# Three input chunks summed behind paired modulation blocks, and x loaded on the weights' queue

## The chip, the cores and the metric

One NeuronCore of a Trainium2 chip runs one layer of a transformer-like model in one launch. TensorE (PE) multiplies, VectorE (DVE), ScalarE (ACT) and GpSimd (POOL) work on rows, SyncE (SP) issues most of the transfers. The metric is the device time of one execution in microseconds (us).

## What is computed

One layer on 256 tokens of width 2048, all in float32. A condition vector `c` is turned into six modulation vectors of 2048; with two of them the normalized input is scaled and shifted, and multiplied by `w_in` into 19 chunks of 512 columns and 20 gate columns. Four mixers (mLSTM, MoBA, retention, NSA) work on them, `w_out` brings them back, and a router with 32 experts follows.

```python
mod = jax.nn.silu(c) @ ada_w + ada_b
sh1, sc1, g1, sh2, sc2, g2 = jnp.split(mod[:, None, :], 6, axis=-1)
h = (_rms(x, norm1_g) * (1.0 + sc1) + sh1).astype(dtype)
z = h @ w_in            # chunks m_q, m_k, ..., n_q, n_kc, n_vc, n_ks, ...
...
x = x + g1 * (concatenate([y_m, y_b, y_r, y_n]) @ w_out)
h2 = (_rms(x, norm2_g) * (1.0 + sc2) + sh2).astype(dtype)
return x + g2 * hier_moe(h2, ...)
```

## The kernel before, in words

**The ring.** All weights ahead of the experts come as a stream of 94 items of 2 MB, each a half (1024 of 2048 rows) of a block of 512 columns: `ada` for modulation, `chunk` for `w_in`, `cmp`, `wout`. `weight_stream` (line 117) lists them. SP issues them in order (lines 362 to 371) into a ring of four slots; item i goes where item i-4 was, and SP waits for that one's release: `half_used` if PE reads the item, `ada_half_used` if VectorE does (`by_vector`, line 139). Since SP waits in program order, an item also waits for whatever the items ahead of it wait for.

**Modulation.** `c` goes through SiLU into `csil` (line 1151). The first eight modulation blocks (`ADA_FIRST`, the scale and the shift of the first norm, 512 columns each, in turns) are multiplied on PE: `ada_products` (line 492) does 16 products per block, 8 per half, each of 32 columns of `csil` by 512 of the weights, into four row groups of A. ACT copies A to `ada_s` (line 951), `ada_combine` (line 507) adds the four groups and turns the result into columns, and `ada_finish` (line 1165) adds the bias. With each pair of scale and shift finished, VectorE modulates four of the 16 tiles of `hT` (line 1188) and counts `h_ready`. The other 16 blocks are summed by VectorE, a 512-wide multiply and add for each tile of 128 rows (`ada_accumulate`, line 1195), and PE only combines them.

**The input.** ACT issues x and 16 small loads itself (lines 914 to 940): gains, biases, gate weights, in their given layout. PE turns the small rows into columns (`turn_rows`, line 472), and x, after its rows are normalized, into `hT` (`turn_x`, line 480; ACT copies it back at line 963).

**The chunks.** A chunk is 2 halves. For `n_kc`, `n_vc`, `m_q`, `m_k`, `r_q`, `r_k` the weights stand still and `hT` moves (line 537, 64 products of 256 columns per chunk); for the others `hT` stands still (line 545, 32 products of 512 columns). In this float32 kernel each product is two instructions. Chunks use the two halves of the PSUM buffer W in turns; ACT copies each to `Z` (line 992). The first halves of `n_kc` and `n_vc` lie within the modulation (`AFTER_ADA`, line 114): they need only half of `hT`.

**The order.** `ORDER` (lines 75 to 92) is a list of steps written out by hand, and every engine goes through its own part of each step in that order. After each chunk stand small steps ("the gap"): norms, transposes, attention scores, one `ada`. `place_sums` puts the PE part of an `ada` behind the next chunk. `extras` (line 582) is the product with the 20 gate columns, `gates` (lines 585, 1243) makes the mLSTM's gate rows, `cmp_hid` (lines 592, 1277) is NSA's compression: VectorE makes two block sums out of `n_kc` and `n_vc`, and PE multiplies each by one ring item.

Of the kernel before, what the change touches and what calls it, by code (L numbers as in the profile page):

```python
# [9 lines left out]
ALU = mybir.AluOpType  # L23
# [31 lines left out]
NX = 2 * H + 3 * H  # L55

# [3 lines left out]
for _n, _w in (('ident', P), ('tri', P), ('ones', P), ('sel4', P), ('iota', 32),  # L60
# [49 lines left out]
CHUNKS = [a for s, a in ORDER if s == 'chunk']  # L110
# [3 lines left out]
AFTER_ADA = {4: CHUNKS[0], 5: CHUNKS[1]}  # L114


def weight_stream():

    halves = []
    for n in range(len(ADA_FIRST)):  # L120
        halves += [('ada', n, 0), ('ada', n, 1)]
        if n in AFTER_ADA:
            halves.append(('chunk', AFTER_ADA[n], 0))
    for step, arg in ORDER:
        if step == 'chunk' and arg in AFTER_ADA.values():
            halves.append(('chunk', arg, 1))
        elif step in ('chunk', 'ada', 'cmp_hid'):
            halves += [('cmp' if step == 'cmp_hid' else step, arg, 0), ('cmp' if step == 'cmp_hid' else step, arg, 1)]
    return halves + [('wout', n, hf) for n in range(D // 512) for hf in range(2)]
# [9 lines left out]
def by_vector(item):  # L139

    return item[0] == 'ada' and item[1] >= len(ADA_FIRST)


def halves_used(i):

    v = sum(by_vector(STREAM[j]) for j in range(i))
    return i - v, v
# [22 lines left out]
    "hh_turned", "hT_ready", "y_copied", "scattered", "x_loaded", "c_loaded", "c_turned", "late_loaded", "c_tanh", "x_squared", "gains_ready",  # L170
# [37 lines left out]
def build_program(nc, a, out):  # L208
    with ExitStack() as ctx:
# [1497 lines left out]
```

## Time and profile before

| | |
|---|---|
| three timed runs | 1849.34, 1854.16, 1855.04 us; median 1854.16 |
| the profiled execution | 1856.19 us, its span 1854.4 us |
| PE busy / weight loads | 1408.7 us (76%) / 880.4 us (47%) |
| VectorE, ACT, POOL busy | 422.7 us (23%), 206.6 us (11%), 32.7 us (2%) |
| moved | 613.03 MB, mean 331 GB/s |
| mean granted clock of PE | 0.886 of full |

Busy times are sums over the span; a stage can have another limit than the mean shows. A line number names the place in the kernel before. In the timeline an entry is a group of like instructions: start, the time from its first to its last end, engine, line, operation, output and inputs, count; in square brackets the idle time of the engine ahead of it and what ended that.

### The profile page before, as it was taken

To read this page: it belongs to the slowest core of one execution; us is meant where nothing else is said; L and a number is where in the kernel's file an instruction comes from. 1 tells how busy PE (TensorE), PEld (TensorE's weight loads), DVE (VectorE), ACT (ScalarE), POOL (GpSimd) and SP (SyncE) were. 2 spreads that over 40 slices of the span, in tenths; PEclk is the share of its full clock that TensorE was granted. 3 is DMA by queue.
4 is the path that set the end of the run, shared out by engine and by line. 5 is a ranking of instruction groups with operands and counts; after the bars stand their busy time and mean duration, and the time that the engine had idled before them with its cause. 6 is when DMAs were issued, how large, how long until landed. Compare 5 with 4: busy or idle time off the path is not lost.

```text
span 1854.4 us, 28387 instructions
## 1 busy us (share of the span) xinstructions
PE 1408.7 (76%) x12911; PEld 880.4 (47%) x12911; DVE 422.7 (23%) x699; ACT 206.6 (11%) x424; POOL 32.7 (2%) x31
## 2 busy tenths in 40 slices
PE   2799999999999798997666566666665666666665
PEld 0467545585445674445353334443433434343443
DVE  0004343657354453002101001001010010100104
ACT  1100001101000010012101110111110101111011
POOL 0000000000000001002000000000000000000000
PEclk9888999999999899998887888778877888878787
DMA  8996576656864765332999999999999999999995
GB/s 311 386 374 239 196 283 248 272 229 236 317 234 179 313 245 215 139 143 92 410 427 420 422 426 392 427 421 417 427 398 428 424 415 427 416 418 426 389 428 215
DMA packets 48014, 613.03 MB, mean 331 GB/s; under 512 B 9096, under 2 KB 9776, under 8 KB 10128
## 3 DMA queue, kind: packets, MB, share of 16 engines
q1 hardware_dynamic: 41648, 601.97, 78.9%
q0 software_dynamic: 1088, 6.21, 0.9%
q10 hardware_dynamic: 5152, 2.85, 0.5%
q8 instruction: 117, 1.92, 0.4%
q14 instruction: 9, 0.07, 0.0%
HBM read 608.92 MB, written 2.10 MB: 329 GB/s over the span
## 4 chain that ended last, share of the span: by engine, by line
PE 52%; DMA 36%; DVE 6%; issue 3%; ACTq 2%; ACT 1%; POOL 0%; SPq 0%; DVEq 0%
DMA ring<-in_exp_w 32%; PE W L545 15%; PE W L537 8%; PE M L865 7%; PE W L793 6%; PE W L836 4%; DMA ring<-in_stream 4%; PE A L891 3%; PE W L824 2%; DVE ada_s L1206 2%; PE A L503 1%; DVE Z L1133 1%; ACTq L935 1%; PE A L520 1%; PE M L582 1%
## 5 line engine op out<-in xcount | busy, mean ns | idle before, releaser
L865 PE MATMUL M<-ring,Z 128*32 128x128 f32 x8192 | 321.5, 324 | 212.6 <-DMA ring<-in_exp_w 151.1
L865 PEld LDWEIGHTS M<-ring,Z 128*32 128x32 f32 x8192 | 279.5, 131 | 271.3 <-DMA ring<-in_exp_w 182.9
L545 PE MATMUL W<-ring,buf_h 128*128 128x512 f32 x768 | 333.7, 595 | 2.7 <-DMA ring<-in_stream 2.7
L545 PEld LDWEIGHTS W<-ring,buf_h 128*128 128x128 f32 x768 | 145.6, 191 | 183.1 <-issue 183.1
L891 PE MATMUL A<-ring,tmp 128*32 128x512 f32 x1024 | 157.8, 750 | 73.4 <-DMA ring<-in_exp_w 63.4
L1627 DVE SCALAR_TENSOR_TENSOR tmp<-tmp,M 128x128 f32<-128x128 f32 x32 | 9.2, 287 | 797.7 <-ACT tmp L1106 797.7
L537 PE MATMUL W<-buf_h,ring 128*128 128x256 f32 x768 | 177.9, 396 | 16.4 <-DMA ring<-in_stream 14.5
L1206 DVE SCALAR_TENSOR_TENSOR ada_s<-ring,small,ada_s 128x512 f32<-128x512 f32 x240 | 180.5, 752 | 8.5
L537 PEld LDWEIGHTS W<-buf_h,ring 128*128 128x128 f32 x768 | 152.7, 200 | 41.9 <-issue 17.5
L793 PE MATMUL W<-ring,buf_x 128*128 128x512 f32 x256 | 110.9, 593 | 1.2 <-ACT buf_x L1062 1.2
L891 PEld LDWEIGHTS A<-ring,tmp 128*32 128x32 f32 x1024 | 32.3, 123 | 166.8 <-DMA ring<-in_exp_w 95.2
L1118 ACT ACTIVATE Z<-A 32x512 f32<-32x512 f32 x128 | 75.2, 588 | 202.0 <-PE A L891 200.8
L836 PE MATMUL W<-Z,tmp 128*128 128x512 f32 x128 | 67.1, 663 | 28.1 <-DVE Z L1133 19.1
L793 PEld LDWEIGHTS W<-ring,buf_x 128*128 128x128 f32 x256 | 48.3, 190 | 60.3 <-issue 58.8
L824 PEld LDWEIGHTS W<-tmp,buf_x 128*128 128x128 f32 x576 | 66.4, 195 | 10.5 <-issue 8.7
L824 PE MATMUL W<-tmp,buf_x 128*128 128x128 f32 x576 | 68.1, 280 | 1.7 <-DVE tmp L1133 1.7
L1106 ACT ACTIVATE tmp<-M 128x128 f32<-128x128 f32 x32 | 8.9, 277 | 517.6 <-PE M L865 517.6
L992 ACT ACTIVATE Z<-W 128x1024 f32<-128x1024 f32 x16 | 16.4, 1024 | 404.4 <-PE W L545 299.9
L503 PE MATMUL A<-ring,csil 128*32 128x512 f32 x256 | 35.3, 695 | 33.9 <-DVE csil L1151 27.0
L836 PEld LDWEIGHTS W<-Z,tmp 128*128 128x128 f32 x128 | 25.3, 207 | 64.7 <-issue 39.0
L1133 DVE TENSOR_TENSOR Z<-W,Z 128x2048 f32<-128x2048 f32 x16 | 36.7, 2291 | 68.8 <-PE W L836 68.8
L1133 DVE TENSOR_TENSOR modc<-A,cols_b 128x4 f32<-128x4 f32 x16 | 2.6, 161 | 156.1 <-PE A L520 156.1
(282 smaller groups left out, 661.2 us busy)
## 6 DMA issues: line engine op xcount, KB each, us to landing
ring<-in_exp_w SPq DMA_DIRECT2D x192, 2048.0 KB, 16.3
ring<-in_stream SPq DMA_DIRECT2D x94, 2048.0 KB, 8.6
buf_x<-in_x ACTq DMA_DIRECT2D x1, 2048.0 KB, 11.4
buf_h<-in_x POOLq DMA_DIRECT2D x1, 2048.0 KB, 13.1
out<-Z SPq DMA_DIRECT2D x2, 1024.0 KB, 3.9
g1b<-in_ada_b POOLq DMA_DIRECT2D x1, 1024.0 KB, 12.3
g2b<-in_ada_b POOLq DMA_DIRECT2D x1, 1024.0 KB, 16.5
consts<-in_consts POOLq DMA_DIRECT2D x1, 1024.0 KB, 18.5
```

The lines of the kernel that those rows point to most:

```text
L503: ins = pe.matmul(A[32 * j:32 * j + 32, :], csil[:, 32 * kk:32 * kk + 32], w[:, 512 * k:512 * k + 512], start=(kk < 4), stop=(kk >= 12))
L520: ins = pe.matmul(A[:, b:b + 1], ada_s[:, b * P:(b + 1) * P], sel[:, 0:1], start=True, stop=True)
L537: ins = pe.matmul(W[:, o + h * T:o + h * T + T], w[:, 512 * k + h * P:512 * k + h * P + P], hT[:, kk, :], start=(kk == 0 and h % 2 == 0), ...
L545: ins = pe.matmul(W[:, o + tt * 512:o + tt * 512 + 512], hT[:, kk, tt * P:tt * P + P], w[:, 512 * k:512 * k + 512], start=(kk == 0), stop= ...
L793: ins = pe.matmul(W[:, o + tt * 512:o + tt * 512 + 512], YT[:, kk, tt * P:tt * P + P], w[:, 512 * k:512 * k + 512], start=(kk == 0), stop= ...
L824: ins = pe.matmul(W[:, k * P:k * P + P], xs[:, tt, k * P:k * P + P], tmp[:, 128 * tt:128 * tt + 128], start=(tt == 0), stop=(tt == 1))
L836: ins = pe.matmul(W[:, 512 * b:512 * b + 512], GT[:, tt * P:tt * P + P], ysb[:, 512 * b:512 * b + 512], start=True, stop=True)
L865: ins = pe.matmul(M[32 * c:32 * c + 32, 512 * w13:512 * w13 + 128], XT[:, kk, 32 * q:32 * q + 32], w[:, 512 * k + 128 * c:512 * k + 128 * ...
L891: ins = pe.matmul(A[32 * m:32 * m + 32, :], hTs[:, 32 * c:32 * c + 32], w[:, 2048 * c2 + 512 * m:2048 * c2 + 512 * m + 512], start=(c == 0 ...
L1118: ins = act.activation(ysb[32 * q:32 * q + 32, 512 * m:512 * m + 512], A[32 * m:32 * m + 32, :], ACT.Copy)
L1133: return dve.tensor_tensor(o, x, y, op)
L1206: ins = dve.scalar_tensor_tensor(ada_s[:], w, cs[:, kk:kk + 1], ada_s[:], ALU.mult, ALU.add)
```

## The change

It does this:

- `n_q`, `n_kc` and `n_vc` are no longer chunks of the order but "early": their weights come as eight items of 1.5 MB, each 256 rows (two tiles k) of all three. One early item stands behind each pair of `ada` items, and the last one ahead of its pair. The stream has 96 items, with the same bytes.
- The first eight modulation blocks are paired: block n has the 256 scale and the 256 shift columns for tiles 2n and 2n+1. VectorE sums its first half (`ada_rows`) into one of two buffers `ada_s`, PE multiplies its second half, VectorE adds the two, PE combines, and VectorE modulates two tiles.
- PE then adds these two tiles to `n_kc` and `n_vc` (in W), and one block later to `n_q` (in M), the one k ahead of the combine and the other behind it. The last instruction of the latter frees the early item.
- x is issued by SP behind the first two ring items. The scaling of x moves from VectorE to ACT, the mean's division to POOL. The small inputs come packed from the host in three arrays; `turn_rows` and the copies behind it are gone.
- `ORDER` begins with `extras` and `ada 8`; the gaps' steps stand one chunk later than before, from `cmp_out` on up to `b_v`. `gates` and `cmp_hid` are now in one gap; two `ada` stand behind `r_k`.

The diff, cut to its core:

```diff
-ADA_FIRST = [4, 0, 5, 1, 6, 2, 7, 3]
+N_PAIRED = 8
...
-ORDER = [('chunk', 'n_kc'), ('extras', 0), ('ada', 8),
-         ('chunk', 'n_vc'), ('gates', 0),
-         ('chunk', 'n_q'), ('cmp_hid', 0), ('norm', 'n_q'), ('ada', 9),
-         ('chunk', 'n_ks'), ('cmp_out', 0), ('turn', 'n_q'), ('norm', 'n_ks'), ('ada', 10),
...
-         ('chunk', 'm_o'), ('ada', 17),
...
-         ('chunk', 'r_q'), ('turn', 'b_k'), ('scores', 'moba'), ('ada', 22),
-         ('chunk', 'r_k'), ('turn_p', 'moba'), ('ada', 23),
+EARLY = ('n_kc', 'n_vc', 'n_q')
+ORDER = [('extras', 0), ('ada', 8),
+         ('chunk', 'n_ks'), ('gates', 0), ('cmp_hid', 0), ('norm', 'n_q'), ('ada', 9),
+         ('chunk', 'n_vs'), ('cmp_out', 0), ('turn', 'n_q'), ('norm', 'n_ks'), ('ada', 10),
...
+         ('chunk', 'm_o'), ('turn_p', 'win'), ('pv', 'win'), ('ada', 16),
...
+         ('chunk', 'r_q'), ('turn', 'b_k'), ('scores', 'moba'), ('ada', 21),
+         ('chunk', 'r_k'), ('turn_p', 'moba'), ('ada', 22), ('ada', 23),
          ('chunk', 'r_g'), ('pv', 'moba'), ('r_scores', 0), ('turn_y', 'b'), ('r_pv', 0), ('turn_y', 'r')]
...
 def weight_stream():
+    items = []
+    for n in range(N_PAIRED):
+        if n == N_PAIRED - 1:
+            items.append(('early', n, 0))
+        items += [('ada', n, 0), ('ada', n, 1)]
+        if n < N_PAIRED - 1:
+            items.append(('early', n, 0))
...
 def by_vector(item):
-    return item[0] == 'ada' and item[1] >= len(ADA_FIRST)
+    return item[0] == 'ada' and (item[1] >= N_PAIRED or item[2] == 0)
...
         def _(sp):
-            sp.dma_start(consts[:, 0:P], a['consts'][:, 0:P]).then_inc(sem["c_loaded"], 16)
-            sp.dma_start(rows[0:16, 0:P], a['c'].rearrange("o (k p) -> (o k) p", p=P)).then_inc(sem["c_loaded"], 16)
...
+                    elif STREAM[i - RING][0] == 'early':
+                        sp.wait_ge(sem["early_used"], early_halves)
...
+                n = 3072 if kind == 'early' else HALF
+                sp.dma_start(ring[i % RING][:, 0:n], a['stream'][i][:, 0:n]).then_inc(slot_full[i % RING], 16)
+                if i == 1:
+                    sp.dma_start(xs, a['x'][0].rearrange("(a p) d -> p a d", p=P)).then_inc(sem["x_loaded"], 16)
...
+            pool.tensor_scalar(rsx, ssx, 1.0 / D, EPS, ALU.mult, ALU.add).then_inc(sem["x_ms"], 1)
...
-            pool.wait_ge(sem["h_ready"], 4)
+            pool.wait_ge(sem["h_ready"], N_PAIRED)
             pool.dma_start(g1b[:], a['ada_b'][0:1, 2 * D:3 * D].to_broadcast([P, D])).then_inc(sem["late_loaded"], 16)
...
+            for n in range(N_PAIRED):
+                if n == N_PAIRED - 1:
+                    half[0] += 1
                 ada_products(n)
+                if n > 0:
+                    w = ring[early_slot[n - 1] % RING]
+                    early_plain('n_q', n - 1, 0, w, 2048)
                 ada_combine(n)
+                if n > 0:
+                    early_plain('n_q', n - 1, 1, w, 2048).then_inc(sem["early_used"], 1)
+                else:
                     turn_x()
+                    pe.wait_ge(sem["xT_copied1"], 4)
+                i = early_slot[n]
+                w = ring[i % RING]
+                pe.wait_ge(slot_full[i % RING], 16 * (i // RING + 1))
+                pe.wait_ge(sem["h_ready"], n + 1)
+                early_turned('n_kc', n, w, 0)
+                early_turned('n_vc', n, w, 1024)
...
+            w = ring[early_slot[-1] % RING]
+            early_plain('n_q', N_PAIRED - 1, 0, w, 2048)
+            early_plain('n_q', N_PAIRED - 1, 1, w, 2048).then_inc(sem["early_used"], 1)
...
         def _(act):
-            act.dma_start(xs, x0).then_inc(sem["x_loaded"], 16)
...
-            act.dma_start(wxv[:, :, 2 * H:NX], w_in[:, :,
-                    COL['n_g']:COL['n_g'] + 3 * H]).then_inc(sem["misc_loaded"], 16)
...
+            act.dma_start(cols[:], a['cols']).then_inc(sem["cols_loaded"], 16)
+            act.dma_start(consts[:, 0:N_FIRST], a['consts'][:, 0:N_FIRST]).then_inc(sem["first_loaded"], 16)
+            act.dma_start(wx, a['wx']).then_inc(sem["misc_loaded"], 16)
+            act.dma_start(w2c, a['w2c']).then_inc(sem["misc_loaded"], 16)
...
+            act.activation(xs[:, 0, :], xs[:, 0, :], ACT.Copy, scale=rsx[:, 0:1])
+            act.activation(xs[:, 1, :], xs[:, 1, :], ACT.Copy, scale=rsx[:, 1:2]).then_inc(sem["xhat_ready1"], 1)
...
         def _(dve):
+            for n in range(N_PAIRED):
+                ada_rows(n, 0, n + 1)
+                item_done(dve, 'ada', n)
+                tt_op(ada_s[n % 2][:], ada_s[n % 2][:], A[:], ALU.add).then_inc(sem["ada_added"], 1)
+                dve.wait_ge(sem["ada_summed"], n + 1)
...
+                dve.wait_ge(sem["xT_copied1"], n // 2 + 1)
+                for k in range(k0, k0 + 2):
+                    ins = dve.tensor_scalar(hT[:, k, :], hT[:, k, :], gsc[:, k:k + 1], modc[:, KT + k:KT + k + 1],
+                                            ALU.mult, ALU.add)
+                ins.then_inc(sem["h_ready"], 1)
```

`ada_rows(n, hf, last)` is the body of the old `ada_accumulate` for one half; `early_turned` and `early_plain` are the two forms of a chunk's products for one or two tiles k.

## Rows read from the trace of the kernel before

**Rows 1.** Busy time, clock share, DMA share and GB/s of two stages (us).

```profile
400.00:600.00 200.00, 197.16 (x603) 103.68 (x602) 108.96 (x171) 17.10 (x29) 4.25 (x3) 1.00 0.65 252
780.00:1854.00 1074.00, 709.13 (x10235) 454.36 (x10233) 118.53 (x230) 135.58 (x304) 11.66 (x7) 0.83 0.91 380
```

**Rows 2.** Timeline of the first 52 us: start, us, engine, line, operation.

```profile
6.60 22.79 ACTq L935 DMA_DIRECT2D PA<-in_w_in  x1
32.93 1.91 ACT L946 ACTIVATE Z<-buf_x 128x2048 f32<-128x2048 f32 x1
...
33.98 5.46 PE L503 MATMUL A<-ring,csil 128*32 128x512 f32 x32 [27.04 <-DVE csil L1151]
...
46.75 1.94 PE L489 MATMUL W<-consts,buf_x 128*128 128x128 f32 x16
...
50.06 1.94 ACT L963 ACTIVATE buf_h<-W 128x1024 f32<-128x1024 f32 x2 [0.27 <-PE W L489]
```

**Rows 3.** Timeline, what a paired step is made of.

```profile
41.48 3.64 PE L503 MATMUL A<-ring,csil 128*32 128x512 f32 x32 [0.26 <-DVE modc L1133]
...
55.23 1.05 PE L520 MATMUL A<-consts,ada_s 128*128 128x1 f32 x8 [0.72 <-ACT ada_s L951]
...
61.18 3.29 PE L503 MATMUL A<-ring,csil 128*32 128x512 f32 x16 [2.72 <-DMA ring<-in_stream]
...
75.95 17.07 PE L537 MATMUL W<-buf_h,ring 128*128 128x256 f32 x64 [2.16 <-DMA ring<-in_stream]
...
97.63 14.08 PE L537 MATMUL W<-buf_h,ring 128*128 128x256 f32 x64
...
156.05 11.78 DVE L1206 SCALAR_TENSOR_TENSOR ada_s<-ring,small,ada_s 128x512 f32<-128x512 f32 x15
...
173.00 27.20 PE L545 MATMUL W<-ring,buf_h 128*128 128x512 f32 x63
```

**Rows 4.** Ring items at line 371: issues in a window, and their time to landing.

```profile
L371 SPq DMA_DIRECT2D ring<-in_stream x1: 328/328/328, 161.6 to 161.6; - x1
...
DMA to landing us min/median/max: 7.5/7.5/7.5
...
L371 SPq DMA_DIRECT2D ring<-in_stream x2: 328/380/431, 607.2 to 607.6; - x2
...
DMA to landing us min/median/max: 9.0/11.2/13.4
```

**Rows 5.** Timeline, extras, gates, block sums, `cmp_hid` and the two chunks behind.

```profile
144.19 11.19 PE L582 MATMUL M<-PA,buf_h 128*128 128x20 f32 x64
...
172.56 0.60 PE L589 MATMUL M<-consts,zx 128*4 128x128 f32 x4
...
180.41 3.47 DVE L1133 TENSOR_TENSOR pad<-Z,cols_c 128x960 f32<-128x960 f32 x2
...
200.47 7.25 PE L598 MATMUL M<-pad,ring 128*128 128x60 f32 x64
...
217.38 29.40 PE L545 MATMUL W<-ring,buf_h 128*128 128x512 f32 x64 [2.52 <-DMA ring<-in_stream]
...
250.57 27.63 PE L545 MATMUL W<-ring,buf_h 128*128 128x512 f32 x64
```

**Rows 6.** Busy time by engine, granted clock and DMA in two stretches.

```profile
76.00:80.00 4.00, 4.00 (x10) 3.19 (x11) 0.00 (x0) 0.00 (x0) 0.00 (x0) 0.50 1.00 422
...
148.00:152.00 4.00, 4.00 (x20) 4.00 (x21) 0.00 (x0) 0.00 (x0) 0.00 (x0) 0.50 0.76 324
```

**Rows 7.** Timeline, a late ring item at `r_q`, and the way from `r_k` to `r_g`.

```profile
621.10 29.68 PE L537 MATMUL W<-buf_h,ring 128*128 128x256 f32 x128 [9.50 <-DMA ring<-in_stream]
...
684.07 1.02 PE L517 MATMUL A<-ada_s,consts 128*128 128x512 f32 x2
...
685.79 0.48 DVE L1204 TENSOR_SCALAR ada_s<-ring,small 128x512 f32<-128x512 f32 x1
...
686.62 27.70 PE L545 MATMUL W<-ring,buf_h 128*128 128x512 f32 x64 [0.22 <-DMA ring<-in_stream]
```

More of the change, by code:

```diff
@@ L109, with part_of @@
 ORDER = place_sums(ORDER)
-CHUNKS = [a for s, a in ORDER if s == 'chunk']
+CHUNKS = list(EARLY) + [a for s, a in ORDER if s == 'chunk']
 MIX_Y = {'m': 0, 'b': 1, 'r': 2, 'n': 3}
-AFTER_ADA = {4: CHUNKS[0], 5: CHUNKS[1]}
+def part_of(n):
+    return ADA_LATER[n - N_PAIRED] // 4, ADA_LATER[n - N_PAIRED] % 4
 def weight_stream():
[L119 to L123, printed above, removed]
-    for step, arg in ORDER:
[L125 to L129, printed above, removed]
+    items = []
[5 more added lines that the diff above has]
+            items.append(('early', n, 0))
+    for step, arg in ORDER:
+        if step in ('chunk', 'ada', 'cmp_hid'):
+            items += [('cmp' if step == 'cmp_hid' else step, arg, 0), ('cmp' if step == 'cmp_hid' else step, arg, 1)]
+    return items + [('wout', n, hf) for n in range(D // 512) for hf in range(2)]
 STREAM = weight_stream()
@@ L139, in by_vector @@
 def by_vector(item):
-    return item[0] == 'ada' and item[1] >= len(ADA_FIRST)
+    return item[0] == 'ada' and (item[1] >= N_PAIRED or item[2] == 0)
 def halves_used(i):
     v = sum(by_vector(STREAM[j]) for j in range(i))
-    return i - v, v
+    e = sum(STREAM[j][0] == 'early' for j in range(i))
+    return i - v - e, v, e
 PE_BASE = halves_used(EXPERT_BASE)[0]
@@ L531, in chunk_half @@
                 w = half_arrives()
-                if name in ('m_q', 'm_k', 'r_q', 'r_k', 'n_kc', 'n_vc'):
+                if name in ('m_q', 'm_k', 'r_q', 'r_k'):
                     for h in range(H):
@@ L1210, in ada_accumulate @@
[L1210 to L1211 removed]
+                    ada_rows(n, hf, N_PAIRED + 2 * (n - N_PAIRED) + hf + 1)
             def out_norm(who, hs):
@@ L1677, in stream_half @@
     rows = slice(1024 * hf, 1024 * hf + 1024)
+    if kind == 'early':
+        tiles = slice(256 * arg, 256 * arg + 256)
+        parts = [rows_by_partition(inputs['w_in'][0, tiles, COL[n]:COL[n] + GW], 2) for n in EARLY]
+        return np.concatenate(parts + [np.zeros((P, HALF - 3072), np.float32)], 1)
+    if kind == 'ada' and arg < N_PAIRED:
+        w = np.asarray(inputs['ada_w'][0, rows])
+        return rows_by_partition(np.concatenate([w[:, D + 256 * arg:D + 256 * arg + 256],
+                                                 w[:, 256 * arg:256 * arg + 256]], 1), 8)
     if kind == 'ada':
-        return rows_by_partition(inputs['ada_w'][0, rows, 512 * ADA[arg]:512 * ADA[arg] + 512], 8)
+        o = 512 * ADA_LATER[arg - N_PAIRED]
+        return rows_by_partition(inputs['ada_w'][0, rows, o:o + 512], 8)
     if kind == 'chunk':
```

323 lines of the change are left out of this document (152 added, 171 removed).

## The prediction

> **What bounds the kernel now.** I read the stage table first [rows 1]. From 780 us on the experts run behind their weights, DMA 0.91 busy; nothing there is touched. Between 200 and 780 us the matmuls are the bound: PE is busy 197 of 200 us in the middle. So the change has to win before that, and I went through the timeline of the first 217 us, then the waits of PE between the chunks.
>
> The start stands still: ACT issues its small loads itself, and one of them (48-byte pieces, line 935) holds its queue 22.8 us, so the first modulation products start at 33.98 [rows 2]. From there to 217.38, where PE takes up chunk `n_ks` [rows 5], three chunks, the extras, the gates and `cmp_hid` are done. The question is where the new order starts `n_ks`, and what it still owes then.
>
> **Start-up.** Four loads on ACT replace seventeen there and two on SP, and `c` comes ready as columns. The ring's first item no longer shares its way with x. Ring items: one alone lands 7.5 us after issue; two issued together after 9.0 and 13.4, so 4.4 more each [rows 4]. Two ring items, x and 0.8 MB of packed loads (7.1 MB, at 4.4 to 4.9 us per 2.1 MB) are in at about 18.5. Then: two squares at 1.91 [rows 2] = 3.9; two POOL steps and handovers, estimated 1.8; two scaling copies on ACT in place of DVE, priced as the squares, 3.9: x is normalized at 28.1. The turning took 5.25 us before (46.75 to 52.0 [rows 2]); PE has idled, so I allow 7.2: 35.3. Products(0) and `ada_rows(0,0)` lie in this wait, PE's first at about 14, 20 us earlier than now. The eight `n_kc` and eight `n_vc` products of step 0 cost 32 instructions at 14.08/64 = 0.22, so 7.04 [rows 3]: step 1 starts at t1 = 42.4.
>
> **The paired steps: what PE has to do.** Per step: products of one half, 16 of the 32 instructions of a 3.64 row, 1.83; combine 1.05; `n_q` 8 instructions of the 64 in 27.2 us, 3.4; turned products 7.04 [rows 3]. Together 13.3. VectorE's half, 8 rows of 512, is half of 11.78 + 0.48, about 6.2, and its addition of A hides under `n_q`'s first k; both run beside PE's work. PE's three chunks cost what they did. By work alone the eight steps need 107 us.
>
> **What the ring allows.** Here I differ from the work count. Items go three to a step over four slots: ada(n,0), ada(n,1), early n. Ada(n+1,0) goes into the slot of early n-1, and that is released by the last `n_q` product of block n-1, which PE issues in step n behind products (1.83), k0 (1.7), combine (1.05) and k1 (1.7): R = 6.2 us into the step. SP issues in order, so ada(n+1,1), whose own slot has long been free, waits with it. Then two items must land, 13.4, and only then can products(n+1) begin. The step is R + 13.5 = 19.7 us, not 13.3, whatever the engines do; PE idles some 6 us in each. The transfers of a step are 5.8 MB; after early n has landed DMA is idle until the next release.
>
> **The clock.** Behind gaps of 2.7 and 2.2 us PE ran at 1.2 GHz: 76 to 80 us show 0.50 of full clock [rows 6], and the 64 turned products from 75.95 took 17.07 instead of 14.08, so 1.2 GHz held for 6 us of dense work. The products behind the gap that ended at 61.18 took 3.29 instead of 1.83 [rows 3]. With a 6 us gap in each step, R becomes: products 3.3, k0 2.05 to 3.0, combine 1.05, k1 1.7, so 8.1 to 9.1, I take 8.6, step 22.1. Warm end 6.2; cold end 11 (all at 1.2 GHz but combine).
>
> The sum: t1 42.4 (no gap ahead, R 6.2) gives t2 = 62.1; four steps of 22.1, t6 = 150.5. For the last step early 7 is placed ahead of both modulation items, so three must land: 8.6 + 17.4, t7 = 176.5. Then 8.6 + 7.04 + 3.4: 195.5, the three chunks are done. Extras 11.2 [rows 5], unchanged: 206.7. `n_ks` 0 is issued when early 7 is released at 195.5, behind ada(8,1), so it lands at 209 at best; POOL's three late loads of 1 MB, which wait for the last `h_ready` as before, fall into the same stretch: 209.5. Now it is 217.38. The early stage so gives 7.9 us, of the 20 won at the start.
>
> **What is owed then.** Before, gates came behind `n_vc`, and VectorE's gate rows and the two block sums ran under chunk `n_q`. Now `gates` and `cmp_hid` stand together behind `n_ks`, with nothing of PE between. `gates_turned` at 173.2, first block sum ready at 183.9 (180.41 + 3.47) [rows 5]: 10.7 us in which PE waits, and behind it wait `cmp_hid`, its two slots and `n_vs`. From 209.5: `n_ks` 27.6 + 2.4 for the clock behind the extras (0.50 at 148 to 152, in the midst of them [rows 6]); sum and gates 1.65; wait 10.7; `cmp_hid` 2 x 7.25 warm [rows 5], in a slow clock more, 17.4 taken (14.5 to 21). `n_vs` starts at 269.3; before, 250.57. That is +18.7. At 250.57 the old order also had `cmp_out`, `turn n_q` and one modulation sum behind it (from the end of `n_ks`, 217.38 + 29.40, to 250.57), the new one has them ahead: +4.0.
>
> **Later gaps.** Fifteen chunks are left in both, each gap with the same steps, since `m_o`'s empty gap takes up the shift. One is new: behind `r_k` come ada 22 and ada 23. `r_g` 0 then goes into the slot of ada(22,0), not of `r_k` 0. VectorE begins that half 1.7 us after `r_k` ends (684.07, 685.79 [rows 7]) and needs 6.2; the transfer 7.8: `r_g` starts 15.7 after `r_k`'s end, not 2.55 (686.62): +13.1, and 1.9 for the clock behind the gap. That this happens the trace has once: `r_q` waited 9.5 us at 611.6 [rows 7], where VectorE was late with ada(20,1) (released 607.2) and the next items landed behind it. That wait stays. Conv `m_q`, scores and `pv` move one gap; their work is the same, cover one chunk either way, 0, bounds -3 to +3. The fewer semaphores and constants cost nothing.
>
> Sum: +18.7 + 4.0 + 13.1 + 1.9 = +37.7 on the span of 1854.4, 1892.1. The profiled execution took 1856.2, the median is 1854.2, so I hold the sum against the median: **1892**.
>
> **A rule of the skill.** The step hangs on 13.4 us for two items [rows 4]. The Trainium skill (DMA: Bandwidth & Descriptors, section "Anatomy of one DMA — SWDGE (gpsimd) path") puts a DMA at about 2.0 us plus bytes over 436 GB/s. It was fitted on GpSimd's path; two items would by an estimate from it land after 11.6 us, each step would be 1.8 shorter, and the kernel about 13 us faster than my sum, near 1879. The trace differs (13.4 for two, 7.5 at best for one), so rows decide.
>
> **The rivals.**
> Ring hidden, so faster: if slots come free in time, PE work sets the step. 42.4 + 7 x 13.3 + 3.4 = 139, extras 150, `n_ks` about 153 instead of 209.5: 1892 - 56 = 1836. It decides from the point where the slot of early n-1 is free 13.5 us ahead of products(n+1) while PE is busy; the code frees it 7.04 us ahead of the end of the turned products. Against it stands the 9.5 us wait of the same kind. 0.05.
> Clock stays up: PE at 2.4 GHz through the gaps saves 2.4 in each of six steps, 3 in `cmp_hid`, 2.4 + 1.9 behind the other gaps: 1892 - 22 = 1870. For it: the gaps here lie behind 7 us of dense products, not behind other gaps. Against it: two gaps under 3 us that ended in 0.50. With landings of 12.4 (7.5 and 4.9) 1864 is the floor, still slower than before. 0.14.
> Clock down for long: R = 11 and turned products begun at 1.2 GHz, three to four more us a step, `cmp_hid` 21: 1892 + 25 = 1917. 0.10.
> The two late waits are covered: VectorE reaches the gate rows or ada 22 earlier than I think: 1892 - 25.7 = 1866. Against it: it works in program order, and both start on something PE gives only at the chunk's end. 0.06.
> The change doesn't do what it says (x or the columns late, the first products still at 34): +15 to 20, since x already ends at 18.5 on the path: 1910. 0.05.
> My forecast, all as summed, 1880 to 1903: 0.60.
>
> **Range and chances.** 80 percent from the warm case's middle to the long low clock: 1868 to 1909. A measurement here tells 0.3% (5.6 us) from no change; faster only by the first rival, 0.05; within 0.3% needs two of the gains at once, 0.03; slower 0.92.
>
> **What would show it.** Products steps 19 to 23 us apart with a PE wait of some 6 us on `ring<-in_stream` in each; two ring issues within 1 us of the last `n_q` product of a step; DMA share in 60 to 175 near 0.65; last `n_q` product at 190 to 200; a PE gap of 10 to 11 us between gates and `cmp_hid`; a PE wait of 12 to 14 us ahead of `r_g`. Wrong if the steps are 13 to 15 us apart, or if `cmp_hid` follows the gates at once.

## The result, and the profile after

The changed kernel takes 1905.56 us (median of 4 runs, 1900.99 to 1910.23); beside it the kernel before took 1853.98. The ratio is 1.0283, 95% interval 1.0252 to 1.0315. The forecast was 1892, range 1868 to 1909: the direction and the range held, and the time came out 13.6 us above the forecast. The profiled execution of after spans 1902.2 us, that of before 1854.4: +47.8 where the sum said +37.7. The readings below go by these two executions, in which the sum is 10.1 short.

From the page of after, the busy times and the chain of work that ended last, by engine:

```profile
PE 1413.1 (74%) x12779; PEld 883.5 (46%) x12779; DVE 472.2 (25%) x772; ACT 205.6 (11%) x414; POOL 33.2 (2%) x33
...
PE 50%; DMA 40%; DVE 5%; issue 3%; ACT 1%; POOL 0%; SPq 0%; ACTq 0%; DVEq 0%
```

The time went at three places. The first is the paired steps. The timeline of PE in after (start, us, engine, line, operation, idle before it and what ended that) shows step 0, the starts of steps 1, 3 and 7 and step 2 whole, then `n_ks`; it answers to [rows 2, 3]. Below it is SP's issue of the next ring items in step 2:

```profile
14.78 3.64 PE L493 MATMUL A<-ring,csil 128*32 128x512 f32 x16 [14.78 <-DMA ring<-in_stream]
...
29.38 6.02 PE L480 MATMUL W<-consts,buf_x 128*128 128x128 f32 x32 [8.15 <-ACT buf_x L949]
...
43.66 1.92 PE L493 MATMUL A<-ring,csil 128*32 128x512 f32 x16
...
62.83 3.64 PE L493 MATMUL A<-ring,csil 128*32 128x512 f32 x16 [5.82 <-DMA ring<-in_stream]
66.40 2.90 PE L530 MATMUL M<-ring,buf_h 128*128 128x512 f32 x4
69.14 0.95 PE L511 MATMUL A<-consts,ada_s 128*128 128x1 f32 x8
69.95 1.96 PE L530 MATMUL M<-ring,buf_h 128*128 128x512 f32 x4
71.75 7.07 PE L520 MATMUL W<-buf_h,ring 128*128 128x256 f32 x32
84.81 3.64 PE L493 MATMUL A<-ring,csil 128*32 128x512 f32 x16 [6.00 <-DMA ring<-in_stream]
...
171.58 3.64 PE L493 MATMUL A<-ring,csil 128*32 128x512 f32 x16 [9.60 <-DMA ring<-in_stream]
...
206.89 30.06 PE L554 MATMUL W<-ring,buf_h 128*128 128x512 f32 x64 [5.32 <-DMA ring<-in_stream]
```
```profile
71.94 1.28 SPq L369 DMA_DIRECT2D ring<-in_stream  x3
```

The products start 19 us earlier than before. Then the steps (L493 to L493) are 19 to 22 us apart, the last one 24.5, and PE stands some 6 us in each for a ring item (9.6 ahead of the last). The work inside step 2 takes 16.0 us, with the clock at 0.50 from 62 to 66 us; step 1, at 1.00 from 48 to 56 us, takes 13.4. The last `n_q` product ends at 71.9; SP issues the next two items from 71.94 on (the early item follows them), and products(3), at 84.81, begin 12.9 after that. At `n_ks` (206.89) the new order leads by 10.5 us (217.38 in [rows 5]).

The second place is the gap between `n_ks` and `n_vs`, PE's timeline, with the granted clock of that stretch (a line of the busy times by window: PE, weight loads, DVE, ACT, POOL, then clock, DMA share, GB/s):

```profile
248.87 13.88 PE L622 MATMUL M<-pad,ring 128*128 128x60 f32 x64 [10.67 <-DVE pad L1123]
262.54 13.86 PE L622 MATMUL M<-tmp,ring 128*128 128x60 f32 x64
276.19 29.54 PE L554 MATMUL W<-ring,buf_h 128*128 128x512 f32 x64
...
249.00:277.00 28.00, 28.00 (x129) 27.64 (x130) 3.63 (x4) 0.00 (x0) 0.00 (x0) 0.50 0.21 75
```

PE waits 10.67 us for the block sum, and then both halves of `cmp_hid` take 13.9 instead of 7.25 [rows 5]: the granted clock is 0.50 throughout, 1.2 GHz, though PE is busy 28.00 of 28 us. The lead of 10.5 has become a lag: 276.19 against 250.57 in [rows 5], +25.6.

The third is behind `r_k`. The timeline of PE shows the chunks `m_k`, `r_q` and `r_g`, to be read against [rows 7], and the first `w_out` block, in after and then in before:

```profile
419.08 29.55 PE L546 MATMUL W<-buf_h,ring 128*128 128x256 f32 x128 [4.04 <-DMA ring<-in_stream]
...
654.85 29.80 PE L546 MATMUL W<-buf_h,ring 128*128 128x256 f32 x128 [8.18 <-DMA ring<-in_stream]
...
733.43 29.62 PE L554 MATMUL W<-ring,buf_h 128*128 128x512 f32 x64 [13.16 <-DMA ring<-in_stream]
...
780.05 13.90 PE L817 MATMUL W<-ring,buf_x 128*128 128x512 f32 x32
```
```profile
729.29 13.90 PE L793 MATMUL W<-ring,buf_x 128*128 128x512 f32 x32
```

So against before: +25.6 at `n_vs`, +35.2 at `b_v`, +33.75 at `r_q` (654.85), +46.8 at `r_g` (733.43 against 686.62), +50.8 at the first `w_out` block, +47.8 at the end.

### The profile page after: what moved, and what is told of

Same layout as the page of the kernel before. It is cut to its first block, busy times and chain, and to the rows that moved or that the text cites. A ratio compares the mean times of both kernels' runs of the same rounds, so it can differ in the third digit from the quotient of the medians.

```text
span 1902.2 us, 28192 instructions
## 1 busy us (share of the span) xinstructions
PE 1413.1 (74%) x12779; PEld 883.5 (46%) x12779; DVE 472.2 (25%) x772; ACT 205.6 (11%) x414; POOL 33.2 (2%) x33
## 4 chain that ended last, share of the span: by engine, by line
PE 50%; DMA 40%; DVE 5%; issue 3%; ACT 1%; POOL 0%; SPq 0%; ACTq 0%; DVEq 0%
DMA ring<-in_exp_w 32%; PE W L554 15%; DMA ring<-in_stream 7%; PE M L889 6%; PE W L817 6%; PE W L546 5%; PE A L915 3%; PE W L860 3%; PE W L848 2%; PE M L530 2%; DVE ada_s L1179 1%; PE M L622 1%; PE A L493 1%; DVE Z L1123 1%; DMA buf_x<-in_x 1%
## 5 line engine op out<-in xcount | busy, mean ns | idle before, releaser
L889 PE MATMUL M<-ring,Z 128*32 128x128 f32 x8192 | 311.0, 317 | 219.2 <-DMA ring<-in_exp_w 143.9
L889 PEld LDWEIGHTS M<-ring,Z 128*32 128x32 f32 x8192 | 270.7, 128 | 275.1 <-DMA ring<-in_exp_w 175.3
L554 PE MATMUL W<-ring,buf_h 128*128 128x512 f32 x704 | 311.7, 604 | 18.5 <-DMA ring<-in_stream 18.5
L1179 DVE SCALAR_TENSOR_TENSOR ada_s<-ring,small,ada_s 128x512 f32<-128x512 f32 x296 | 222.6, 752 | 10.5
L554 PEld LDWEIGHTS W<-ring,buf_h 128*128 128x128 f32 x704 | 135.9, 195 | 186.6 <-issue 186.6
L915 PE MATMUL A<-ring,tmp 128*32 128x512 f32 x1024 | 163.5, 774 | 73.9 <-DMA ring<-in_exp_w 64.8
L546 PE MATMUL W<-buf_h,ring 128*128 128x256 f32 x512 | 114.9, 388 | 12.2 <-DMA ring<-in_stream 12.2
L546 PEld LDWEIGHTS W<-buf_h,ring 128*128 128x128 f32 x512 | 99.5, 195 | 26.7 <-issue 12.6
L493 PE MATMUL A<-ring,csil 128*32 128x512 f32 x128 | 27.1, 992 | 53.2 <-DMA ring<-in_stream 53.2
L520 PE MATMUL W<-buf_h,ring 128*128 128x256 f32 x256 | 56.7, 379 | 1.2 <-ACT buf_h L952 1.2
L520 PEld LDWEIGHTS W<-buf_h,ring 128*128 128x128 f32 x256 | 48.5, 190 | 11.0 <-issue 3.4
L983 ACT ACTIVATE Z<-W 128x1024 f32<-128x1024 f32 x13 | 13.3, 1024 | 364.6 <-PE W L554 307.8
## 6 DMA issues: line engine op xcount, KB each, us to landing
ring<-in_exp_w SPq DMA_DIRECT2D x192, 2048.0 KB, 16.2
```

The lines of the kernel that those rows point to most:

```text
L493: ins = pe.matmul(A[32 * j:32 * j + 32, :], csil[:, 32 * k:32 * k + 32], w[:, 512 * k:512 * k + 512], start=(k < 4), stop=(k >= 4))
L520: ins = pe.matmul(dst[:, h * T:h * T + T], w[:, first + 512 * k + h * P:first + 512 * k + h * P + P], hT[:, kk, :], start=(kk == 0 and h % ...
L546: ins = pe.matmul(dst[:, h * T:h * T + T], w[:, 512 * k + h * P:512 * k + h * P + P], hT[:, kk, :], start=(kk == 0 and h % 2 == 0), stop=( ...
L554: ins = pe.matmul(dst[:, tt * 512:tt * 512 + 512], hT[:, kk, tt * P:tt * P + P], w[:, 512 * k:512 * k + 512], start=(kk == 0), stop=(kk == ...
L889: ins = pe.matmul(M[32 * c:32 * c + 32, 512 * w13:512 * w13 + 128], XT[:, kk, 32 * q:32 * q + 32], w[:, 512 * k + 128 * c:512 * k + 128 * ...
L915: ins = pe.matmul(A[32 * m:32 * m + 32, :], hTs[:, 32 * c:32 * c + 32], w[:, 2048 * c2 + 512 * m:2048 * c2 + 512 * m + 512], start=(c == 0 ...
```

## The experiments

All ratios are against the kernel before, run beside each on the same chip; the changed kernel stands at 1.0283. What follows PE's first `w_out` block (729.29 in before, 780.05 in after) is the same work in every kernel, and yet took between 1115 and 1127 us in the profiled executions of the fourteen kernels (1125.1 in before, 1122.2 in after). So a difference of spans can be off by several us, and where it matters the start of that block is given.

**1. Both `n_q` products in their own step.** The early item comes free in the step it belongs to.

```diff
-                if n > 0:
...
-                    early_plain('n_q', n - 1, 0, w, 2048)
                 ada_combine(n)
-                if n > 0:
-                    early_plain('n_q', n - 1, 1, w, 2048).then_inc(sem["early_used"], 1)
...
                 early_turned('n_vc', n, w, 1024)
+                early_plain('n_q', n, 0, w, 2048)
+                early_plain('n_q', n, 1, w, 2048).then_inc(sem["early_used"], 1)
```

> The changed kernel with one thing moved: both n_q products of block n stand in step n, behind the turned products, so the early item is freed at the end of its own step instead of some 8 us into the next. Ring theory (a step lasts R + 13.5 us, R being the time from its first product to the release): the slot for ada(n+1,0) is then free a whole step earlier, the wait of about 5.7 us ahead of each step goes, the clock stays up, and what is left is PE's own chain: 1.8 + 0.9 + 0.95 + 1.3 + 7.1 + 3.6 = 15.6 us a step, so the extras start near 160 instead of 191.1 and the kernel is at about 1905.6 - 31 = 1875. Rival (transfer rate or PE work sets the step, 21 us whatever the order): extras still at 188 to 192, time within 4 us of 1905.

Measured: 1873.78, ratio 1.0086 [1.0060, 1.0111]; against the changed kernel's 1.0283 that is 2% or 36 us less (28.0 by the spans, 1902.2 to 1874.2; `w_out` starts 24.5 earlier, at 755.59). PE's timeline, its waits in the first 220 us, and its clock in 2 us windows of step 1:

```profile
46.72 1.92 PE L493 MATMUL A<-ring,csil 128*32 128x512 f32 x16
...
51.89 9.91 PE L520 MATMUL W<-buf_h,ring 128*128 128x256 f32 x32 [1.31 <-DVE buf_h L1196]
...
65.17 1.92 PE L493 MATMUL A<-ring,csil 128*32 128x512 f32 x16
...
70.33 8.83 PE L520 MATMUL W<-buf_h,ring 128*128 128x256 f32 x32 [1.31 <-DVE buf_h L1196]
```
```profile
PE A L493 <- DMA ring<-in_stream: 14.9, 2, 14.6
...
PE W L520 <- DVE buf_h L1196: 9.2, 7, 1.3
```
```profile
52.00:54.00 2.00, 2.00 (x5) 1.64 (x6) 0.00 (x0) 0.00 (x0) 0.00 (x0) 0.50 1.00 426
...
58.00:60.00 2.00, 2.00 (x11) 1.77 (x10) 1.93 (x3) 0.00 (x0) 0.00 (x0) 1.00 0.97 412
```

Of the 53.2 us that PE stood for the ring in seven waits, 14.9 are left, 14.6 of them the start. `n_ks` starts at 184.63 instead of 206.89. So the late release of the early item set the period. The steps are 17.3 to 18.5 us apart where 15.6 was expected: the turned products take 8.7 to 10.1 instead of 7.1. In steps 1 to 3, where I looked, the clock falls to between 0.50 and 0.59 for 2 to 4 us under them, although no gap is longer than 1.31 us. The extras start at 170.70, not near 160. That the time comes so close to the expected 1875 is in part luck: the steps gave some 10 us less than the expectation took.

**2. Gates ahead of the chunk.** VectorE's gate rows and block sums get `n_ks` as their cover.

```diff
-ORDER = [('extras', 0), ('ada', 8),
-         ('chunk', 'n_ks'), ('gates', 0), ('cmp_hid', 0), ...
+ORDER = [('extras', 0), ('gates', 0), ('blocks', 0), ('ada', 8),
+         ('chunk', 'n_ks'), ('cmp_hid', 0), ...
```

`blocks` is the part of `cmp_hid` on VectorE that makes the two block sums.

> The changed kernel with the gates ahead of ada 8 and the block sums behind them, so that VectorE does both under chunk n_ks, as the kernel before did under n_q. Theory: the 10.7 us wait ahead of the first cmp_hid product goes, and with it the low clock, so each half of cmp_hid takes 7.3 instead of 13.9 us and n_vs 27.6 instead of 29.5: 1905.6 - 10.7 - 13.3 - 1.9 = 1880. Rival (cmp_hid is slow for another reason, its block buffers or the slot loads): the wait goes, the halves stay near 13.9, 1895.

Measured: 1877.52, ratio 1.0111 [1.0088, 1.0135]. PE's timeline behind `n_ks`:

```profile
237.51 7.33 PE L622 MATMUL M<-pad,ring 128*128 128x60 f32 x64
244.68 7.31 PE L622 MATMUL M<-tmp,ring 128*128 128x60 f32 x64
...
253.47 30.64 PE L554 MATMUL W<-ring,buf_h 128*128 128x512 f32 x64 [1.48 <-DMA ring<-in_stream]
```

The wait of 10.67 is gone and both halves run at 2.4 GHz (7.33 and 7.31); `n_vs` starts 22.7 us earlier than in the changed kernel. The place had cost more than its wait: the clock added some 13 us (27.5 from the first product to the last of both halves, against 14.5 here). One part of the expectation missed: `n_vs`, behind a new wait of 1.48 us for its ring item, takes 30.64 and not 27.6 (granted clock 0.50 from 254 to 258 us).

**3. `r_g` ahead of the second modulation sum.** In `weight_stream` the two halves of ada 23 come behind the items of `r_g`.

```diff
+        if (step, arg) == ('ada', 23):
+            continue
...
+    items += [('ada', 23, 0), ('ada', 23, 1)]
```

PE's count of ring items follows the new order.

> The changed kernel with the two items of r_g ahead of the two of ada 23 in the stream, the work of all engines unchanged. Theory: r_g's first item follows the release of r_k's first half again, the 13.2 us wait ahead of r_g goes and 1.9 us of low clock: 1905.6 - 15 = 1890. Rival (VectorE, with two modulation blocks in one gap, is what is late, and the wait turns up at the sums behind r_g or at w_out): 1900 or more.

Measured: 1886.37, ratio 1.0164 [1.0135, 1.0193]. PE's timeline, `r_g` behind its turns with no wait:

```profile
717.97 27.63 PE L557 MATMUL W<-ring,buf_h 128*128 128x512 f32 x64
```

The chunk starts 15.5 us earlier than in the changed kernel (733.43) and takes 27.63 instead of 29.62. Of the 15.5 us, 2.5 were there at `r_q` already (652.38 for 654.85), so the edit gives 13.0 and 2.0, the 15 expected.

**4. All three edits together.**

> The three edits of the other runs together. If the causes are separate they add: -31 - 26 - 15 = -72, 1834, which is below the kernel before at 1854. If the early steps' gain is given back at n_ks because its items come late, about 1845.

Measured: 1842.09, ratio 0.9920 [0.9894, 0.9945], span 1839.8: faster than the kernel before.

```profile
178.54 30.20 PE L557 MATMUL W<-ring,buf_h 128*128 128x512 f32 x64 [3.94 <-DMA ring<-in_stream]
...
209.40 7.33 PE L621 MATMUL M<-pad,ring 128*128 128x60 f32 x64
216.57 7.31 PE L621 MATMUL M<-tmp,ring 128*128 128x60 f32 x64
...
715.83 14.02 PE L816 MATMUL W<-ring,buf_x 128*128 128x512 f32 x32
```

So the three places hold the whole loss, and their causes are separate: the first `w_out` block starts 24.5, 24.0 and 16.0 us earlier with the single edits (755.59, 756.07 and 764.01 for 780.05), 64.5 in sum, and 64.2 earlier with all three. By spans the single edits seem to give more, 28.0 + 26.6 + 18.6 = 73.2 against 62.4 together; that difference of 11 lies behind the start of the block, where no edit acts.

**5. Dense products in the wait ahead of `cmp_hid`.** Is the slow clock there the wait's doing?

```diff
                 elif step == 'cmp_hid':
+                    for _ in range(12):
+                        pe.matmul(W[:, 1024:1536], ident, hT[:, 0:2, :], start=True, stop=True)
```

> The changed kernel with twelve dense products into a free part of W put into PE's wait between gates and cmp_hid; they are overwritten by n_vs and fit into the 10.7 us. Theory (cmp_hid is slow because PE's clock fell in the wait and did not come back under 60-column products): the halves take 7.3 instead of 13.9 us and n_vs loses its 1.9, so 1905.6 - 15 = 1890, with the wait itself still there in another form. Rival (cmp_hid behind the gates is slow for its buffers or for VectorE's second block sum): halves near 13.9, 1905.

Measured: 1899.90, ratio 1.0228 [1.0198, 1.0258], between the two forecasts of 1890 and 1905. PE's timeline, and its clock by 2 us windows:

```profile
238.51 10.47 PE L618 MATMUL W<-buf_h,consts 128*128 128x512 f32 x24
...
249.39 11.21 PE L624 MATMUL M<-pad,ring 128*128 128x60 f32 x64 [0.41 <-DVE pad L1125]
260.39 13.86 PE L624 MATMUL M<-tmp,ring 128*128 128x60 f32 x64
274.05 28.77 PE L554 MATMUL W<-ring,buf_h 128*128 128x512 f32 x64
```
```profile
250.00:252.00 2.00, 2.00 (x21) 2.00 (x19) 2.00 (x2) 0.00 (x0) 0.00 (x0) 1.00 0.03 8
252.00:254.00 2.00, 2.00 (x14) 2.00 (x13) 0.66 (x1) 0.00 (x0) 0.00 (x0) 0.58 0.00 0
254.00:256.00 2.00, 2.00 (x11) 2.00 (x11) 0.00 (x0) 0.00 (x0) 0.00 (x0) 0.50 0.00 0
```

The fill kept the clock up through the wait (1.00 in each window from 238 to 252 us), and 3 us into `cmp_hid` it fell all the same, with PE busy all of the time. My theory, that the wait is what lowers the clock, does not hold: with the wait filled, `cmp_hid` still takes 24.7 us. The same 60-column products keep 2.4 GHz in the kernel before, in experiment 2 and in 4, where they follow a full chunk almost at once (237 to 252 us in experiment 2: 1.00). What differs is not settled: in 5 the 0.41 us gap, the kind or amount of the work ahead, or the transfers beside it (DMA share 0.93 in that stretch of experiment 2, 0.03 and 0.00 in these windows). The Trainium skill (TensorE: Matmul & The Clock Gate, section "What's actually happening") says the gate is set by how busy TensorE has been recently. These windows do not agree with it: the granted clock fell with PE busy 2.00 of 2 us, and the measurement decides.

**6. The step with less PE work.**

```diff
-                early_turned('n_vc', n, w, 1024)
+                if n in (0, N_PAIRED - 1):
+                    early_turned('n_vc', n, w, 1024)
```

> The changed kernel without the n_vc products in the early steps 1 to 6 (so n_vc comes out wrong); the transfers, their order and their releases stay. That takes 3.5 us of PE's work out of each of six steps, behind the release of the early item. Ring theory: the steps stay 21 to 22 us apart, the extras still start at 188 to 194, the time stays within 4 us of 1905. Rival (PE's work sets the step): 6 x 3.5 = 21 us less, 1885.

Measured: 1901.92, ratio 1.0243 [1.0215, 1.0270].

```profile
62.76 3.26 PE L493 MATMUL A<-ring,csil 128*32 128x512 f32 x16 [9.02 <-DMA ring<-in_stream]
...
83.10 3.33 PE L493 MATMUL A<-ring,csil 128*32 128x512 f32 x16 [9.10 <-DMA ring<-in_stream]
```

3.5 us of PE work left each of six steps, and 3.1 of it came back as wait (6.0 to 9.1); these steps are 20.4 us apart instead of 21.1, and the extras start at 188.33. The PE work behind the release does not set the step.

**7. Half of VectorE's modulation item.**

```diff
-                n = 3072 if kind == 'early' else HALF
+                n = 3072 if kind == 'early' else HALF // 2 if kind == 'ada' and arg < N_PAIRED and hf == 0 else HALF
```

VectorE's loop over the rows of this half is cut to four in the same way.

> The changed kernel with only half of VectorE's item of each paired block loaded and summed (1 MB and 4 rows for 2 MB and 8, so the modulation is wrong); PE's work and the release of the early item stay. This item is one of the two whose landing ends the step's wait. Ring theory: each of seven steps is shorter by half an item's transfer, 2.2 to 2.5 us, so about 1905.6 - 16 = 1890. Rival (VectorE's sum sets the step): it is shorter by 3 us of sum too, but only what lies ahead of the products can count, and steps would fall by 5 or more, 1870.

Measured: 1878.01, ratio 1.0129 [1.0097, 1.0161].

```profile
57.90 3.13 PE L493 MATMUL A<-ring,csil 128*32 128x512 f32 x16 [3.31 <-DMA ring<-in_stream]
...
93.98 1.92 PE L493 MATMUL A<-ring,csil 128*32 128x512 f32 x16 [3.22 <-DMA ring<-in_stream]
```

The time lies between the two forecasts, 1890 and 1870, so the steps must decide. They are 16.4 to 18.1 apart (the last 20.6), the waits 3.0 to 3.3. From the issue of the next items to the products that wait for them 9.9 to 10.2 us pass, against 12.5 to 12.9 in the changed kernel: the megabyte less. The rest of a step's gain is a release that comes 6.5 us after the first product instead of 8.0 to 9.1, in the steps whose products run at the full clock (1.92). The start is 2.3 us shorter too. The rival can be read off the changed kernel itself, in VectorE's timeline of step 3, where PE's products run from 84.81 to 88.45:

```profile
80.33 5.48 DVE L1179 SCALAR_TENSOR_TENSOR ada_s<-ring,small,ada_s 128x512 f32<-128x512 f32 x7
88.58 0.69 DVE L1123 TENSOR_TENSOR ada_s<-ada_s,A 128x512 f32<-128x512 f32 x1 [2.77 <-PE A L493]
```

VectorE's sum is done at 85.8 and stands 2.77 us for PE, so it does not set the step. With 1 and 6: the step is release plus landing, as the forecast had it.

**8. Only the packed gate weights, in the kernel before.** Is the start-up gain to be had without the pairing?

```diff
-            act.dma_start(wxv[:, :, 0:2 * H], w_in[:, :,
-                    COL['m_i']:COL['m_i'] + 2 * H]).then_inc(sem["misc_loaded"], 16)
-            act.dma_start(wxv[:, :, 2 * H:NX], w_in[:, :,
-                    COL['n_g']:COL['n_g'] + 3 * H]).then_inc(sem["misc_loaded"], 16)
+            act.dma_start(wx, a['wx']).then_inc(sem["misc_loaded"], 16)
```

> The kernel before with one thing of the change alone: the gate weights come as one packed load instead of two with 32- and 48-byte pieces. Theory: ACT's queue is free 22 us earlier, the first products start when the first ring item is in, at 13 to 15 instead of 34; the transfers then run through until PE takes over as the bound near 60, so of the 20 us some 16 remain: 1854 - 16 = 1838. Rival (the early win is given back behind the transfers, as in the changed kernel): 1850 to 1854.

Measured: 1851.07, ratio 0.9977 [0.9956, 0.9997]. The products start at 13.74, but PE is held again:

```profile
34.31 0.41 PE L475 MATMUL M<-consts,PB 88*128 88x88 f32 x1 [11.17 <-DMA PB<-in_nsa_cmp_pos]
```

The small rows that PE turns into columns land at 34.3, a second bound just behind the first, which the theory of this run had not seen. `n_ks` comes at 209.66 (217.38): 7.7 us won there, some 4 left at the end, inside the rival's 1850 to 1854.

**9. x issued by ACT in the changed kernel.** The `dma_start` of x moves from SP, behind the second item, to ACT, behind the columns.

```diff
-                if i == 1:
-                    sp.dma_start(xs, a['x'][0].rearrange("(a p) d -> p a d", p=P)).then_inc(sem["x_loaded"], 16)
...
+            act.dma_start(xs, a['x'][0].rearrange("(a p) d -> p a d", p=P)).then_inc(sem["x_loaded"], 16)
```

> The changed kernel with x issued by ACT behind the columns instead of by SP behind two ring items. Then x shares its way with the first ring items and lands near 12 instead of 20.4 us; VectorE's first half lands later (13.6 for 9.8). Theory (x is the last to come in the start, and what step 1 starts on): turning x begins 8 us earlier, step 1 some 6 to 8 us earlier, and since each later step hangs on the one before, all of it stays: 1905.6 - 7 = 1899. Rival (the ring's items are the bound in the start too, so the order of the same bytes is worth nothing): within 2 us of 1905.

Measured: 1903.70, ratio 1.0268 [1.0238, 1.0297]: no difference from the changed kernel, where some 7 us were expected.

```profile
28.23 1.86 PE L509 MATMUL A<-consts,ada_s 128*128 128x1 f32 x8 [8.32 <-DMA consts<-in_consts]
```

x is ready at 22.34, later than with SP (20.43) and not near 12, the first products start at 16.27 instead of 14.78, and the constants come only at 28.2. Step 1 begins at 46.08 (43.66). In this start ACT's queue does not bring x forward, and that x is loaded behind two ring items costs nothing.

**10. All packed loads in the kernel before.** No pairing, the old order; columns ready, no turning of rows.

```diff
-                if n == 0:
-                    turn_rows()
...
+            act.dma_start(cols[:], a['cols']).then_inc(sem["rows_loaded"], 16)
             act.dma_start(xs, x0).then_inc(sem["x_loaded"], 16)
+            act.dma_start(consts[:, 0:N_FIRST], a['consts'][:, 0:N_FIRST]).then_inc(sem["c_loaded"], 16)
+            act.dma_start(wx, a['wx']).then_inc(sem["misc_loaded"], 16)
+            act.dma_start(w2c, a['w2c']).then_inc(sem["misc_loaded"], 16)
```

> The kernel before with all of the change's packed loads (columns, gate weights, w2) and the row turning gone, x still issued by ACT, nothing else changed. The run with the packed gate weights alone had its first products at 13.7 us but then stood 11.2 us for the small rows, which landed at 34.3. Theory (the start is worth what it frees, in the old order): products at 13.7, no second wait, n_ks at about 200 instead of 217.4, and all of it stays: 1854 - 14 = 1840. Rival (transfers take it back before PE's dense part): n_ks at 208 to 210, 1850.

Measured: 1836.41, ratio 0.9900 [0.9874, 0.9926], span 1828.8: the best kernel of the study.

```profile
10.42 3.64 PE L485 MATMUL A<-ring,csil 128*32 128x512 f32 x16 [10.42 <-DVE csil L1103]
...
29.73 1.87 PE L504 MATMUL A<-consts,ada_s 128*128 128x1 f32 x8 [9.61 <-DMA consts<-in_consts]
...
201.19 27.70 PE L529 MATMUL W<-ring,buf_h 128*128 128x512 f32 x64 [1.51 <-DMA ring<-in_stream]
```

`n_ks` comes 16.2 us before its old time, and the first `w_out` block 15.9 (713.40 for 729.29): all of it stays, as the theory said. The median is 20.2 below that of the kernel before beside it. What is good in the change is the packed start; the pairing, repaired in three places, comes to the same (0.9920, the intervals overlap).

**11. Experiment 4 with x on ACT.**

> The run with the three edits together (1842) plus x issued by ACT. If x is last in the start there as well, 6 to 7 us less, 1835; if not, 1842.

Measured: 1846.23, ratio 0.9942 [0.9922, 0.9963]: no gain over 4, whose interval overlaps. The wait for the constants is 8.5 us here, step 1 begins at 49.05 (46.68 in 4), and `n_ks` at 187.74 (178.54). As in 9, x only changed places with the constants. That is 2.4 us of the 9.2; most of the rest is the clock: the turned products take 8.8 to 10.2 us in all seven steps, while experiment 4 has two steps with 7.14.

**12. Experiment 10 with the constants ahead of x.**

```diff
-            act.dma_start(xs, x0).then_inc(sem["x_loaded"], 16)
             act.dma_start(consts[:, 0:N_FIRST], a['consts'][:, 0:N_FIRST]).then_inc(sem["c_loaded"], 16)
+            act.dma_start(xs, x0).then_inc(sem["x_loaded"], 16)
```

> The run with all packed loads in the old order, with the constants issued ahead of x on ACT. In that run PE stood 9.6 us at 20.1 for them, since they landed behind x and beside the ring. Theory: the first combine then comes at about 21 instead of 29.7, the second block follows, and its slots are released some 8 us earlier; the transfers then bind again near 60, so about half stays: 4 us less, 1832. Rival (transfers alone bind up to the first chunk): no difference, 1836.

Measured: 1840.62, ratio 0.9928 [0.9907, 0.9948]: no gain over 10. The timelines of ACT and of PE:

```profile
29.62 1.91 ACT L903 ACTIVATE Z<-buf_x 128x2048 f32<-128x2048 f32 x1 [20.20 <-DMA buf_x<-in_x]
...
33.53 0.60 ACT L908 ACTIVATE ada_s<-A 128x512 f32<-128x512 f32 x1
```
```profile
34.27 1.83 PE L504 MATMUL A<-consts,ada_s 128*128 128x1 f32 x8 [15.75 <-ACT ada_s L908]
```

x now arrives at 29.62 instead of 23.85, and the copy that PE's combine needs stands on ACT behind x's squares, so PE waits 15.75 us for that instead of 9.61 for the constants. `n_ks` starts at 208.39, 7.2 us later than in 10. In both orders one of the two loads comes late, and each has the first combine behind it.

## Why the prediction was right, and by what it fell short

**What bounds the kernel, start-up.** Right. Step 1 began at 43.66 (forecast 42.4); x was ready at 20.4 where 18.5 was said, and the steps behind it took 0.7 less.

**The ring's period.** Right in mechanism, and near in size. The forecast had steps at 62.1, 84.2, 106.3, 128.4, 150.5 and 176.5; they came at 62.83, 84.81, 105.75, 126.41, 147.13 and 171.58. R, the time from a step's first product to the release, was 9.1 in the step shown and 8.0 to 8.4 in the next four (8.6 taken); from the issue of the two items to their use 12.5 to 12.9 us passed (13.4 taken); the DMA share from 60 to 175 us 0.67 (near 0.65 said). Experiment 1 shows the release, 7 the transfer, 6 that the PE work behind the release is not it. The eighth step, priced at three whole landings, was 1.6 shorter; the three chunks were done at 191.1 instead of 195.5, of which the extras, and the load of `n_ks` behind them, gave back 1.8. `n_ks` started at 206.89 where 209.5 was said: 2.6 better.

Of the estimate from the Trainium skill (DMA: Bandwidth & Descriptors, section "Anatomy of one DMA — SWDGE (gpsimd) path"), 11.6 us for two items: in steps 1 to 4 of after the second of the two landed 12.0 to 12.4 us after its issue, between the estimate and the 13.4 of [rows 4]. Its result, near 1879, did not come.

**The gap behind `n_ks`: the term that was mis-sized.** The wait was foreseen at 10.7 and was 10.67. But `cmp_hid`, "17.4 taken (14.5 to 21)", took 27.3 up to `n_vs`, outside my own bounds: I let the low clock end within the 60-column products, and it lasted over both halves (0.50). That is +9.9, as much as the whole sum fell short by the spans; the other misses cancel among themselves. [rows 6] had the hint: 148 to 152 us, PE busy 4.00 of 4 and 0.50 during 20-column products. I read it as a delay behind a gap, not as a low clock under a busy PE. Experiments 2 and 5 give it in numbers: 14.5 for both halves behind a chunk, 24.7 behind a dense fill.

**"+4.0" up to the next gaps.** 9.5 came from `n_vs` to `b_v`. The `n_vs` chunk ran 1.9 longer (29.54 against 27.63 in [rows 5]), as the clock came up late (still 0.50 to 0.52 from 276 to 280 us); another 1.2 of a slower chunk follows, and at 419.08 PE waits 4.04 for the ring (2.85 before) with 1.7 more of clock behind. These come to 6.0, against which the gaps between gave 0.5 back: +5.5 on a term to which I had given no clock at all. That the later two chunks are slow by the clock is read from their durations; no experiment isolates it.

**Later gaps.** `r_g` waited 13.16 (13.1 said), its chunk took 1.9 longer (1.9 said), and experiment 3 takes both away. The second sum behind `r_g` cost 2 us more that the sum did not have. Two things went the other way: 1.4 us between `b_v` and `r_q`, where the wait at `r_q` is 8.18 for 9.50, and 3.0 behind the first `w_out` block, which is within what that stage varies from execution to execution (1115 to 1127 us).

Together, with 0.4 less in the steps ahead of `cmp_hid`: -2.6 - 0.4 + 9.9 + 5.5 - 1.4 + 2.1 - 3.0 = 10.1, against 47.8 - 37.7 = 10.1. What came dearer than said adds up to 17.5 us and what came cheaper to 7.4; without the cheaper part the time would have stood outside the range, above 1909. So the range was met with some luck, and the two terms that the low clock touches are those that a next forecast should widen.

**The rivals.** The ring hidden (1836): not in the changed kernel. Nor would it have come to 1836: with the ring's waits all but gone in experiment 1 the steps were 17.3 to 18.5 us apart, not 13.3, and `n_ks` started at 184.63 where this rival had 153, since PE also waits on VectorE in each step (0.88 and 1.31 us), the clock falls, and there both `n_q` products stand in the chain. Clock up (1870): no. Clock down for long (1917, 0.10): in part. `cmp_hid` took more than this rival's 21, while its longer steps did not come. The two late waits uncovered (against 1866): yes, both. The change doing not what it says (1910): no. x ended at 20.4, 2 us after my 18.5, the products started at 14.78, and by experiment 9 the time is the same with x on ACT's queue.

## What to carry to other kernels

When one item of an in-order ring is held into the next step by its last small use, the period is the time to that release plus the landing of what the next step needs, as long as the work behind the release fits into the landing; put the last use in the item's own step. Steps moved past a chunk must be looked at for what ran under that chunk on the other engines. Test the parts of a change alone: here the packed start gave the gain of 1% by itself, and the restructuring hid it behind three losses.

## What the runs showed of the hardware that was not expected

- The clock fell to 1.2 GHz while PE was busy without a gap: in experiment 5 from 1.00 to 0.50 between 250 and 254 us under 60-column products, PE busy 2.00 of 2 us in each window. The same products at the same busy share keep 1.00 from 237 to 252 us in experiment 2. Why is open.
- In experiment 1, gaps of no more than 1.31 us stood in each step, and the turned products behind them took 8.7 to 10.1 us instead of 7.07. The clock was at 0.50 from 52 to 56 us. In experiment 4 two of seven steps with the same gaps kept 7.14 us, at a clock of 1.00 from 52 to 58 us.
- Of the loads that ACT issues in the first 3 us beside SP's ring items, one came very late: in experiment 9 the constants at 28.2 us, issued behind x, and in 12 x at 29.6, issued behind the constants.
